# One weight unit of the last expert item loaded in thirteen transfers instead of one

## The chip, the cores and the metric

The kernel runs on one core of one Trainium2 chip. Its engines are TensorE (PE, with its weight loads shown apart as PEld), VectorE (DVE), ScalarE (ACT), GpSimd (POOL) and SyncE (SP). SP issues nearly all transfers from the chip's memory (HBM) into the on-chip memory (SBUF, 128 partitions); sixteen DMA engines carry them out. The metric is the device time of one execution in microseconds, the median of several runs.

## The reference

The reference is a decoder trunk of two layers over 256 tokens of width 1024 in float32. Each layer has a token mixer (two attention branches and their projections) and a channel mixer. The channel mixer of the second layer is the part this case is about: eight SwiGLU experts, of which each token uses the two with the highest router scores.

```
x = x + token_mixer(x, ...)
h = rms_norm(x, ffn_norm[l])
if l % 2 == 0: x = x + swiglu(h, dense_w_gate_up[l // 2], dense_w_down[l // 2])
else:          x = x + moe_swiglu(h, router_w, expert_w_gate_up, expert_w_down)   # y += gate[e] * swiglu(h, w_gu[e], w_down[e])
```

An expert has a gate-and-up weight of 1024 x 5632 and a down weight of 2816 x 1024, 34.6 MB together. All eight are read once per execution, so the experts' stage moves 277 MB.

## The kernel before

The mixer of layer 0, the dense feed-forward and the mixer of layer 1 come first. Then the tokens are routed and the experts follow as eight items (0 to 7), one expert each. An item gathers its tokens' rows into groups of 32 slots (three groups for most items, two for item 7, by `GROUPS_OF`, line 58) and multiplies them by the expert's weights.

An expert's weights are cut into 24 units (`PER_ITEM`, line 75). A unit is 128 partitions x 2816 float32, so a partition's row has 11264 bytes and a unit 1.44 MB. An item has two halves c = 0 and c = 1; a half has eight units of gate and up (`gate_up_e`, its matmuls at line 1274) and four units of down (`down_block`, line 1307). There are 192 units, numbered by `gu_no` and `dn_no` (lines 80 to 90) in the order in which they are used. Item 7 has the gate-and-up units 164 to 171 (c = 0) and 176 to 183 (c = 1), item 6's last down units 172 to 175 lie between them, and item 7's down units 184 to 191 end the row. Unit 170 is the seventh gate-and-up unit of item 7, first half.

The units go through twelve slots of SBUF in turn (`SLOTS`, line 76). The list `units` (line 490) gives each slot its place: slots 4, 5, 0 and 1 are called m_unit, the other eight s_unit, so a trace's `s_unit` or `m_unit` tells which slot a transfer filled. Unit n is in slot n mod 12; unit 170 is in slot 2, an s_unit.

SP issues the units in number order with `load` (line 710): it waits until TensorE has let go of the unit that was in the slot twelve units earlier (`e_used`, incremented by the unit's last matmul), then starts one transfer of all 128 partitions that increments the slot's semaphore `unit_in` by 16 when it has landed. TensorE waits for that semaphore before the first matmul of the unit (`gate_up_unit`, line 1208, and `down_unit`, line 1218). The transfers of one issuing queue are worked off in order by each DMA engine.

At the end TensorE multiplies unit 191, adds the rows of the last item back to their tokens (`spread_rows`, line 1290), VectorE adds them to the residual (line 2143), and SP writes the output in two transfers (line 755).

Near the program's start ScalarE issues four small loads of norm gains (lines 1402 and 1405), with 16, 16, 6 and 4 rows of 128 float32, and later two stores of 128 rows of 4096 bytes each (line 1677). They are the only transfers of ScalarE's queue.

Of the kernel before, what the change touches and what calls it, by code (L numbers as in the profile page):

```python
# [35 lines left out]
NEXP, TOPK = 8, 2  # L36
# [35 lines left out]
E_UNIT = STRIPS * 2 * PIECE  # L72
E_BLOCKS = E_UNIT // QUARTER
DN_UNITS = KT_D * STRIPS // E_BLOCKS
PER_ITEM = PIECES * (KT_E + DN_UNITS)
SLOTS = 12
assert KT_D * STRIP == PIECE and E_BLOCKS * DN_UNITS == KT_D * STRIPS


def gu_no(i, c, b):  # L80

    return KT_E * c + b if i == 0 else PER_ITEM * i + 12 * c + b - DN_UNITS


def dn_no(i, c, u):

    if c:
        return PER_ITEM * (i + 1) + u + (KT_E - DN_UNITS if i < NEXP - 1 else -DN_UNITS)
    return PER_ITEM * i + 2 * KT_E + u


def packed_experts(gate_up, down):
# [3 lines left out]
    d = down.reshape(e, STRIPS, PIECES, KT_D, STRIP, STRIPS, QUARTER).transpose(0, 2, 3, 5, 1, 4, 6)  # L96
    d = d.reshape(e, PIECES, DN_UNITS, E_BLOCKS, P, QUARTER).transpose(0, 1, 2, 4, 3, 5)
    return np.ascontiguousarray(np.concatenate([g.reshape(e, -1, P, E_UNIT), d.reshape(e, -1, P, E_UNIT)], 1))
# [88 lines left out]
def late_no(i, at, more=0):  # L187
    return i * PER_ITEM + (at + more)


def landed(n):
    return 16 * (n // SLOTS + 1)


def late_landed(i, at):
    return i * (16 * PER_ITEM // SLOTS) + 16 * (at // SLOTS + 1)

# [70 lines left out]
def trunk(nc, a, out, h_rows):  # L268
# [77 lines left out]
    with ExitStack() as ctx:  # L346
# [3 lines left out]
        def sem(name):  # L350
            return ctx.enter_context(nc.semaphore(name))
# [138 lines left out]
        units = [in_mix[3], in_mix[2], in_split[0], in_split[1], in_mix[1], in_mix[0]] + in_split[2:]  # L490
# [57 lines left out]
        d_turned = sem("d_turned")  # L548
        d_y = sem("d_y")
        unit_in = [sem(f"unit{r}_in") for r in range(SLOTS)]  # L550
        e_used = sem("e_used")
        gu_done = sem("gu_done")
        e_silu = sem("e_silu")
# [65 lines left out]
        def _(sp):  # L619
# [71 lines left out]
            def first_free(n):  # L691

                if n == 0:
                    filled_("yT", DEPTH - 1, 1, 1)
                elif n == 1:
                    for t in range(NT):
                        for b in range(2):
                            filled_("br", DEPTH - 1, 1, t, b)
                elif n in (2, 3):
                    sp.wait_ge(split, NU + n - 3)  # L700
                elif n == 4:
                    t_ = tile["mT", DEPTH - 1, 1, 1]
                    sp.wait_ge(drained[t_.bank], t_.done)
                    sp.dma_start(g_row, a["ffn_norm"][DEPTH - 1].partition_broadcast(P)).then_inc(g_row_in, 16)
                elif n == 6:
                    sp.wait_ge(used, used_count[U["wo", DEPTH - 1, 1]])
                elif n == 9:
                    filled_("wo", DEPTH - 1, 1, 1)

            def load(n, e, place):  # L710

                if n < SLOTS:
                    first_free(n)
                else:
                    sp.wait_ge(e_used, n + 1 - SLOTS)
                sp.dma_start(units[n % SLOTS][:, :], a["experts"][e, place]).then_inc(unit_in[n % SLOTS], 16)  # L716

            def load_gate_up(i, c, e):
                for b in range(KT_E):
                    load(gu_no(i, c, b), e, KT_E * c + b)  # L720

            def load_down(i, c, e):
                for u in range(DN_UNITS):
                    load(dn_no(i, c, u), e, PIECES * KT_E + DN_UNITS * c + u)
# [14 lines left out]
            def load_late(i, e):  # L739

                for at in range(PER_ITEM):
                    sp.wait_ge(e_used, late_no(i, at, 1 - SLOTS))
# [18 lines left out]
        def _(pe):  # L761
# [446 lines left out]
            def gate_up_unit(i, c, b):  # L1208

                if isinstance(i, int):  # L1210
                    n = gu_no(i, c, b)
                    pe.wait_ge(unit_in[n % SLOTS], landed(n))
                    return units[n % SLOTS]
                at = KT_E * c + b
                pe.wait_ge(unit_in[at % SLOTS], late_landed(i, at))
                return units[at % SLOTS]
# [36 lines left out]
            def gate_up_e(i, c):  # L1253

                first = isinstance(i, int) and i + c == 0
                for b in range(KT_E):
                    unit = gate_up_unit(i, c, b)
                    if first and b % 2 == 0:
                        pe.wait_ge((first_act, first_dve)[b // 2 % 2], b // 4 + 1)
                    for g in range(groups_of(i)):  # L1260
                        if first:
                            if b == 0 and g == 2:
                                pe.wait_ge(first_dve, 1)
                        elif b == 0:
                            pe.wait_ge(hid_done, stage_ahead(i, c, g))
                            if c == 0 and g == 0 and ordinary(i):
                                if i > 1:
                                    pe.wait_ge(rows_added, 2 * (i - 1))
                            if c == 0:
                                pe.wait_ge(eT_set, groups_before(i) + (g + 1 - GROUPS))  # L1270
                        for gu in range(2):
                            for q in range(STRIPS):
                                at = (2 * q + gu) * PIECE
                                last = pe.matmul(ps[2 * g + gu][strip(q), 0:PIECE], eT[:, g, STRIP * b:STRIP * (b + 1)],  # L1274
                                                 unit[:, at:at + PIECE], start=b == 0, stop=b == KT_E - 1, skip_group_check=True)
                        if b == KT_E - 1 and g < groups_of(i) - 1:
                            last.then_inc(gu_done, 1)
                    last.then_inc(e_used, 1)
                    if c == 1 and b == 1 and isinstance(i, int) and i < NEXP - 1:
                        if i == 0:  # L1280
                            pe.wait_ge(meta_next, 1)
                        else:
                            pe.wait_ge(y_out, groups_before(i))
                        places(i + 2)
# [76 lines left out]
            n = 2 * GL - FIRST_GAINS  # L1361
# [1021 lines left out]
def build(nc, shapes):  # L2383

    args = {n: nc.dram_tensor(f"in_{n}_dram", s, F32, kind="ExternalInput").ap() for n, s in shapes.items()}
    out = nc.dram_tensor("out_dram", (1, T, D), F32, kind="ExternalOutput").ap()
    h_rows = nc.dram_tensor("h_rows_dram", (T, D), F32, kind="Internal").ap()
    trunk(nc, args, out, h_rows)
# [15 lines left out]
```

## Time and profile before

| what | value |
|---|---|
| median of 3 runs (lowest, highest) | 1231.0 us (1230.82, 1231.1) |
| span of the profiled execution | 1231.4 us |
| TensorE busy in it | 1195.9 us (97%) |
| unit transfers in it | 192, 1408 KB each |
| bytes moved per us while units stream | about 422 GB/s |
| last unit landed | 1218.4 us |

The span runs from the first to the last instruction of the execution that the profiler recorded, which is 0.4 us above the median of the timed runs. Times inside the execution are microseconds from the start of the span. A busy TensorE is not TensorE at its peak, since the ends of matmuls are modelled, so what it waits for is read from the idle time that stands in brackets behind an instruction.

### The profile page before, as it was taken

The numbers are of one execution on the slowest core, as the hardware profiler recorded it, in microseconds if no ns is written. First come the engines' busy times: TensorE is split into PE (matmuls) and PEld (weight loads), VectorE is DVE, ScalarE is ACT, GpSimd is POOL, SyncE is SP. The second block draws the span as 40 slices with busy tenths as digits, with TensorE's granted clock in tenths as the row PEclk, the third lists the DMA queues.
The fourth block names the chain that finished last, engine by engine and source line by source line (L and its number), as shares of the span: only waits on it lengthen the run. The fifth ranks groups of instructions, "written<-read, shape, count | busy, mean of one in ns | idle before, by whom it ended". The sixth has DMA issues, their size and how long they took to land.

```text
span 1231.4 us, 27855 instructions
## 1 busy us (share of the span) xinstructions
PE 1195.9 (97%) x12520; PEld 802.7 (65%) x12520; DVE 445.9 (36%) x756; ACT 381.3 (31%) x640; POOL 71.8 (6%) x85
## 2 busy tenths in 40 slices
PE   9999999999999999999999999999997999999976
PEld 7877788888889877787566645644553445445533
DVE  4776665644446676665111101210211012101001
ACT  6698846443337598842000000000000000000000
POOL 0520000000001420000000000000000000000000
PEclk9999999999999999999999999999999999999999
DMA  8643544755445643579999999999999999999993
GB/s 277 222 137 104 171 171 140 239 201 175 150 157 190 212 136 103 172 260 419 425 422 423 421 422 420 423 422 422 423 423 420 423 420 423 423 420 423 423 423 144
DMA packets 73775, 376.31 MB, mean 306 GB/s; under 512 B 7370, under 2 KB 11124, under 8 KB 49076
## 3 DMA queue, kind: packets, MB, share of 16 engines
q1 hardware_dynamic: 72416, 371.04, 77.0%
q8 instruction: 101, 1.65, 0.5%
q0 software_dynamic: 864, 2.36, 0.5%
q10 hardware_dynamic: 372, 1.07, 0.2%
q14 instruction: 22, 0.18, 0.0%
HBM read 372.35 MB, written 2.10 MB: 304 GB/s over the span
## 4 chain that ended last, share of the span: by engine, by line
PE 84%; DMA 12%; ACT 2%; SPq 1%; DVE 1%; issue 1%; DVEq 0%; ACTq 0%
PE ps L1274 26%; PE ps L1307 13%; PE ps L780 12%; PE ps L782 12%; PE ps L781 12%; DMA m_unit<-in_experts_dram 8%; DMA s_unit<-in_experts_dram 3%; PE ps L1290 1%; PE ps L912 1%; PE ps L965 1%; SPq L716 1%; PE ps L905 1%; PE ps L901 1%; PE ps L938 1%; ACT w_hi L1420 1%
## 5 line engine op out<-in xcount | busy, mean ns | idle before, releaser
L1274 PE MATMUL ps<-s_unit,eT 128*32 128x352 f32 x3936 | 300.7, 459 | 5.6 <-DMA s_unit<-in_experts_dram 5.6
L1274 PEld LDWEIGHTS ps<-s_unit,eT 128*32 128x32 f32 x3936 | 138.3, 110 | 155.4 <-issue 111.7
L1763 DVE TENSOR_TENSOR w_lo<-raw,w_hi 128x2048 fp32r<-128x2048 f32 (+3 forms) x93 | 197.1, 2125 | 110.9 <-ACT w_hi L1420 110.3
L1420 ACT CAST w_hi<-raw 128x2048 fp32r<-128x2048 f32 (+3 forms) x93 | 165.5, 1783 | 120.1 <-PE ps L782 105.3
L780 PE MATMUL ps<-w_hi,hT_hi 128*128 128x512 f32 (+1 forms) x464 | 179.8, 387 | 1.7 <-DVE w_lo L2039 0.9
L782 PE MATMUL ps<-w_hi,hT_lo 128*128 128x512 f32 (+1 forms) x464 | 176.5, 380 | 0.0
L781 PE MATMUL ps<-w_lo,hT_hi 128*128 128x512 f32 (+1 forms) x464 | 175.9, 379 | 0.0
L1708 ACT ACTIVATE e_act<-ps 128x352 f32<-128x352 f32 x42 | 19.5, 463 | 500.1 <-PE ps L1274 500.1
L1307 PE MATMUL ps<-s_unit,hidT 128*32 128x256 f32 x1936 | 119.0, 383 | 3.7 <-DMA s_unit<-in_experts_dram 3.7
L1274 PE MATMUL ps<-m_unit,eT 128*32 128x352 f32 x1440 | 110.8, 459 | 5.6 <-DMA m_unit<-in_experts_dram 5.5
L2187 DVE TENSOR_TENSOR e_act<-e_act,ps 128x352 f32<-128x352 f32 x42 | 21.2, 504 | 258.0 <-ACT e_act L1708 256.9
L1307 PE MATMUL ps<-m_unit,hidT 128*32 128x256 f32 x1760 | 110.0, 380 | 4.6 <-DMA m_unit<-in_experts_dram 4.5
L780 PEld LDWEIGHTS ps<-w_hi,hT_hi 128*128 128x128 f32 x464 | 87.2, 188 | 16.6 <-DVE w_lo L1763 1.3
L1307 PEld LDWEIGHTS ps<-s_unit,hidT 128*32 128x32 f32 x1936 | 69.4, 111 | 43.8 <-DMA s_unit<-in_experts_dram 6.1
L782 PEld LDWEIGHTS ps<-w_hi,hT_lo 128*128 128x128 f32 x464 | 87.1, 188 | 16.2
L781 PEld LDWEIGHTS ps<-w_lo,hT_hi 128*128 128x128 f32 x464 | 87.3, 188 | 14.6
L1307 PEld LDWEIGHTS ps<-m_unit,hidT 128*32 128x32 f32 x1760 | 65.4, 110 | 46.2 <-issue 5.8
L1274 PEld LDWEIGHTS ps<-m_unit,eT 128*32 128x32 f32 x1440 | 52.4, 110 | 60.8 <-issue 36.6
L2169 DVE STREAM_TRANSPOSE eT<-h_scaled 128x256 f32<-128x256 f32 x18 | 6.7, 419 | 138.0 <-PE ps L1274 138.0
L2365 POOL DMA_INDIRECT h_scaled<-h_rows_dram,rows_next x18 | 17.3, 961 | 512.7 <-DVE mix L2154 509.3
L1722 ACT ACTIVATE h_scaled<-ps,mix 128x256 f32<-128x256 f32 x21 | 8.7, 472 | 116.9 <-PE ps L1307 116.9
L1410 ACT COPY mix<-ps 128x384 f32<-128x384 f32 (+2 forms) x80 | 37.2, 512 | 12.6 <-PE ps L938 10.5
(221 smaller groups left out, 1159.2 us busy)
## 6 DMA issues: line engine op xcount, KB each, us to landing
s_unit<-in_experts_dram SPq DMA_DIRECT2D x128, 1408.0 KB, 30.8
m_unit<-in_experts_dram SPq DMA_DIRECT2D x64, 1408.0 KB
raw<-in_w_in_dram SPq DMA_DIRECT2D x28, 1024.0 KB, 5.4
raw<-in_dense_w_gate_up_dram SPq DMA_DIRECT2D x20, 1024.0 KB, 5.2
raw<-in_dense_w_down_dram SPq DMA_DIRECT2D x9, 1024.0 KB, 4.9
raw<-in_w_out_dram SPq DMA_DIRECT2D x8, 1024.0 KB, 4.9
raw<-in_w_in_dram SPq DMA_DIRECT2D x8, 672.0 KB, 4.6
raw<-in_w_branch_a_dram SPq DMA_DIRECT2D x4, 1024.0 KB, 5.0
```

What stands on the lines that cost most here:

```text
L716: sp.dma_start(units[n % SLOTS][:, :], a["experts"][e, place]).then_inc(unit_in[n % SLOTS], 16)
L780: pe.matmul(out_, l_hi, w_hi[q][:, cols], start=first, stop=False, skip_group_check=True)
L781: pe.matmul(out_, l_hi, w_lo[q][:, cols], start=False, stop=False, skip_group_check=True)
L782: return pe.matmul(out_, l_lo, w_hi[q][:, cols], start=False, stop=final, skip_group_check=True)
L1274: last = pe.matmul(ps[2 * g + gu][strip(q), 0:PIECE], eT[:, g, STRIP * b:STRIP * (b + 1)], unit[:, at:at + PIECE], start=b == 0, stop=b == ...
L1307: last = pe.matmul(ps[bank][strip(s), at:at + QUARTER], hidT[c][:, g, STRIP * k:STRIP * (k + 1)], unit[:, blk * QUARTER:(blk + 1) * QUARTE ...
L1410: act.copy(dst, src).then_inc(drained[t_.bank], 1)
L1420: act.copy(w_hi[u % SPLIT][:, 0:SIZE[u]], raw[u % RAW][:, 0:SIZE[u]]).then_inc(hi_ready, 1)
L1708: act.activation(e_act[:, g, :], ps[2 * g][:, 0:PIECE], ACT.Silu).then_inc(e_silu, 1)
L1763: dve.tensor_tensor(w_lo[q][:, 0:m], raw[u % RAW][:, 0:m], w_hi[q][:, 0:m].bitcast(F32), ALU.subtract).then_inc(split, 1)
L2187: dve.tensor_tensor(e_act[:, g, :], e_act[:, g, :], ps[2 * g + 1][:, 0:PIECE], ALU.mult).then_inc(hid_done, 1)
L2365: pool.indirect_dma_start(x_rows[:, g, :], None, h_quarters, bass.IndirectOffsetOnAxis(rows_next[:, g:g + 1], 0)).then_inc(rows_in, 16)
```

## The change

For unit 170 alone (`BY_EIGHT`), SP issues twelve transfers of 8 partitions each, for partitions 0 to 95 in order, and then one of 32 partitions for 96 to 127. The twelve count on a semaphore of their own, `eights_in`, and the last one on the slot's `unit_in`. TensorE waits for both before unit 170. The bytes, their source and their place are the same.

```diff
+BY_EIGHT, EIGHTS = (NEXP - 1) * 24 + 2, 12
+        eights_in = sem("eights_in")
                     sp.wait_ge(e_used, n + 1 - SLOTS)
-                sp.dma_start(units[n % SLOTS][:, :], a["experts"][e, place]).then_inc(unit_in[n % SLOTS], 16)
+                if n == BY_EIGHT:
+                    for p in range(0, EIGHTS * 8, 8):
+                        sp.dma_start(units[n % SLOTS][p:p + 8, :], a["experts"][e, place, p:p + 8, :]).then_inc(eights_in, 16)
+                p = EIGHTS * 8 if n == BY_EIGHT else 0
+                sp.dma_start(units[n % SLOTS][p:, :], a["experts"][e, place, p:, :]).then_inc(unit_in[n % SLOTS], 16)
                     pe.wait_ge(unit_in[n % SLOTS], landed(n))
+                    if n == BY_EIGHT:
+                        pe.wait_ge(eights_in, 16 * EIGHTS)
```

On SP, around unit 170, the program before issues this. `m_unit2_64` is the slot of unit 169, `s_unit0_66` that of unit 170, `s_unit1_67` that of unit 171, and an ISA row is a wait or a register instruction.

```order
L716 DMA m_unit2_64<-in_experts_dram 128x2816
L716 ISA
L716 DMA s_unit0_66<-in_experts_dram 128x2816
L716 ISA
L716 DMA s_unit1_67<-in_experts_dram 128x2816
```

At the same place the changed program issues the following, of which the last two of the twelve small transfers are shown, then the one of 32 partitions.

```order
L720 DMA s_unit0_66<-in_experts_dram 8x2816
L720 ISA
L720 DMA s_unit0_66<-in_experts_dram 8x2816
L722 ISA
L722 DMA s_unit0_66<-in_experts_dram 32x2816
L722 ISA
L722 DMA s_unit1_67<-in_experts_dram 128x2816
```

One transfer and its register row have become thirteen of each, ahead of unit 171 and all that follow it in SP's queue; nothing else of SP is moved.

On TensorE, the first matmul of unit 170 stands before as follows, with what it waits for in brackets.

```order
L1274 MATMUL ps3<-m_unit2_64,eT_77 32x352 x4
L1274 MATMUL ps0<-s_unit0_66,eT_77 32x352 [waits unit2_in]
L1274 MATMUL ps0<-s_unit0_66,eT_77 32x352 x3
L1274 MATMUL ps1<-s_unit0_66,eT_77 32x352 x4
L1274 MATMUL ps2<-s_unit0_66,eT_77 32x352 x4
```

And in the changed program:

```order
L1282 MATMUL ps3<-m_unit2_64,eT_77 32x352 x4
L1282 MATMUL ps0<-s_unit0_66,eT_77 32x352 [waits eights_in,unit2_in]
L1282 MATMUL ps0<-s_unit0_66,eT_77 32x352 x3
L1282 MATMUL ps1<-s_unit0_66,eT_77 32x352 x4
L1282 MATMUL ps2<-s_unit0_66,eT_77 32x352 x4
```

The order of TensorE's instructions is the same; that one matmul waits for a second semaphore.

## Rows read from the trace of the kernel before

**Rows 1.** The chain that ended last, its end: start us, us, what.

```profile
1182.31 36.10 DMA s_unit<-in_experts_dram
...
1218.45 4.48 PE ps L1307 x46
```

**Rows 2.** Stretches of the span: busy us of each engine, granted clock, DMA share, GB/s.

```profile
core 0: us, PE busy (x) PEld busy (x) DVE busy (x) ACT busy (x) POOL busy (x), PEclk, DMA share, GB/s
...
1180.00:1200.00 20.00, 15.74 (x220) 7.33 (x216) 2.13 (x4) 0.93 (x2) 0.00 (x0) 1.00 1.01 422
1200.00:1206.00 6.00, 6.00 (x116) 3.82 (x112) 3.08 (x7) 0.00 (x0) 0.00 (x0) 1.00 0.67 281
1206.00:1214.00 8.00, 6.99 (x127) 3.69 (x122) 0.00 (x0) 0.00 (x0) 0.00 (x0) 1.00 0.50 210
1214.00:1218.40 4.40, 2.32 (x42) 1.14 (x34) 0.00 (x0) 0.00 (x0) 0.00 (x0) 1.00 0.14 56
1218.40:1227.00 8.60, 6.42 (x78) 3.65 (x78) 2.07 (x4) 0.95 (x2) 0.00 (x0) 0.80 0.02 4
```

**Rows 3.** TensorE in order of time; in brackets the idle time before.

```profile
1146.85 5.02 PE L1274 MATMUL ps<-s_unit,eT 128*32 128x352 f32 x64
1152.78 7.17 PE L1307 MATMUL ps<-m_unit,hidT 128*32 128x256 f32 x121 [0.91 <-DMA m_unit<-in_experts_dram]
...
1176.37 2.57 PE L1274 MATMUL ps<-s_unit,eT 128*32 128x352 f32 x32 [0.80 <-DMA s_unit<-in_experts_dram]
1179.76 2.57 PE L1274 MATMUL ps<-m_unit,eT 128*32 128x352 f32 x32 [0.81 <-DMA m_unit<-in_experts_dram]
1183.15 2.57 PE L1274 MATMUL ps<-m_unit,eT 128*32 128x352 f32 x32 [0.81 <-DMA m_unit<-in_experts_dram]
1186.53 2.57 PE L1274 MATMUL ps<-s_unit,eT 128*32 128x352 f32 x32 [0.81 <-DMA s_unit<-in_experts_dram]
...
1213.53 2.79 PE L1307 MATMUL ps<-s_unit,hidT 128*32 128x256 f32 x46 [0.58 <-DMA s_unit<-in_experts_dram]
1218.45 4.48 PE L1307 MATMUL ps<-s_unit,hidT 128*32 128x256 f32 x46 [2.13 <-DMA s_unit<-in_experts_dram]
```

**Rows 4.** The page's first part: busy time and instructions of TensorE.

```profile
PE 1195.9 (97%) x12520; PEld 802.7 (65%) x12520; DVE 445.9 (36%) x756; ACT 381.3 (31%) x640; POOL 71.8 (6%) x85
```

**Rows 5.** The page's DMA queues: packets, MB, share of 16 engines' span.

```profile
q8 instruction: 101, 1.65, 0.5%
...
q10 hardware_dynamic: 372, 1.07, 0.2%
```

**Rows 6.** DMA issues: source, queue, count, KB each, us to landing.

```profile
h_rows_dram<-h_scaled ACTq DMA_DIRECT2D x2, 512.0 KB, 9.5
...
mix<-in_attn_norm_dram ACTq DMA_DIRECT2D x1, 8.0 KB, 2.4
mix<-in_ffn_norm_dram ACTq DMA_DIRECT2D x1, 8.0 KB
mix<-in_mla_cq_norm_dram ACTq DMA_DIRECT2D x1, 3.0 KB
mix<-in_mla_ckv_norm_dram ACTq DMA_DIRECT2D x1, 2.0 KB
```

**Rows 7.** SP's line 716 from 1090 to 1190: ns min/median/max, and time to landing.

```profile
L716 SPq FUSED_REGOPS  x28: 37/37/42, 1090.5 to 1182.2; - x28
L716 SPq MOVE s_unit<-in_experts_dram x20: 29/29/37, 1090.6 to 1182.2; - x20
L716 SPq DMA_DIRECT2D s_unit<-in_experts_dram x20: 333/494/6344, 1090.7 to 1182.3; - x20
...
DMA to landing us min/median/max: 29.0/33.2/37.3
```

**Rows 8.** SP in order of time around the issue of units 170 and 171.

```profile
1105.20 3.88 SPq L716 DMA_DIRECT2D m_unit<-in_experts_dram  x2
1112.30 3.88 SPq L716 DMA_DIRECT2D s_unit<-in_experts_dram  x2
1119.71 0.33 SPq L716 DMA_DIRECT2D m_unit<-in_experts_dram  x1
```

## The prediction

> **What bounds the kernel now.** I read the end of the chain of waits first, since only what moves its last piece moves the time. It ends in a unit transfer that was issued at 1182.31 and took 36.10 us to land, and behind it stand 4.48 us of matmuls and the closing steps [rows 1]. A unit in mid-stream comes every 3.385 us (TensorE starts at 1179.76, 1183.15, 1186.53), of which TensorE works 2.57 and waits 0.81 for the transfer [rows 3]. So transfers set the pace, and the 36 us are a queue of ten to eleven units (36.10 / 3.385).
>
> The second view is the table by stretches, because a mean rate hides how the sixteen DMA engines differ. Until 1200 their share is 1.01 at 422 GB/s. From 1206 to 1214 it is 0.50 at 210 GB/s, in a stretch where units are still on the way [rows 2]. That is eight engines at work and eight that are done. The early eight end, on the mean, at 1200 + (0.67 - 0.50) x 2 x 6 = 1202.0; the late eight at 1214 + 0.14 x 2 x 4.4 = 1215.2. The late eight are thus 13.2 us behind, and every unit lands when they bring their part. Half the rate with half the engines also says that an engine doesn't get faster when others rest: 26 GB/s each, before and in the tail.
>
> Why they are behind is an estimate: 101 packets of program code take 0.5% of sixteen engines' span, or 0.005 x 16 x 1231.4 / 101 = 0.98 us each [rows 5], and TensorE has 2 x 12520 instructions to be fetched [rows 4]. All 101 on eight engines would be 12.3 us for each, near the 13.2.
>
> **The change part by part.** *Which engines carry a small transfer.* ScalarE's queue shows it. It has 372 packets [rows 5]: two stores of 128 rows [rows 6] make 256, the four gain loads 16 + 16 + 6 + 4 = 42 rows, which leaves 74 completions. Sixteen for each transfer would be 96; 4 x 16 + 6 + 4 is 74. So a load of six rows was done by six engines and one of four rows by four. A transfer of 8 partitions then uses eight engines with one row each, and that of 32 all sixteen with two rows each. Unit 170 gives eight engines 12 + 2 = 14 rows and the other eight 2, where all had 8: six rows more, six rows fewer.
>
> *What six rows are worth.* A row is 3.385 / 8 = 0.423 us, so 6 x 0.423 = 2.54 us. For the engines that lose six rows this is 2.54 us earlier from unit 170 to the end, since queues are worked off in order and stay full; for the others it is 2.54 us later.
>
> *Completions.* Each small transfer adds one to its eight engines. No row prices a completion. The mean packet of ScalarE's queue, rows included, is 0.002 x 16 x 1231.4 / 372 = 0.11 us [rows 5], so twelve cost 0 to 1.3 us; I take 0.1, as they are the smallest packets of that mean.
>
> *SP.* Twelve more issues at 0.333 + 0.037 + 0.029 us [rows 7] are 4.8 us. SP issued unit 170 at 1112.30 and 171 some 3.5 us later, and was free again until 1119.71 [rows 8]. So 171 is issued about 1.3 us late and 172 on time. Units take 29 to 37 us to land [rows 7], and the early eight still have 13 us less than that, some 20 us, in their queue. Cost nothing; without that cover it would be 1.3.
>
> *The added wait.* It is in front of a matmul behind which TensorE's whole remaining work is queued. If the early eight carry the rows, they have 13.2 - 2 x 2.54 = 8.1 us in hand over the others at unit 170, and the wait is over when the old one is: 0. If the late eight carry them, it is part of the 2.6 below.
>
> *Can TensorE follow?* At units 170 and 171 it is not waiting (5.02 us without idle time from 1146.85) [rows 3]. From there it must take up 2.54 us, from idle time alone: 0.91 at 1152.78, then 0.80, 0.81 and 0.81 up to 1183.15 are 3.33 [rows 3]. It has caught up well before the last units. The 2.13 us of idle time before the last unit then stay as they are, and move as a whole.
>
> *The granted clock.* The last unit's 46 matmuls took 4.48 us where the unit before took 2.79 [rows 3], at a mean granted clock of 0.80 [rows 2], so for a part of the time at the lower level, 1.2 GHz, after TensorE had worked only 2.32 of 4.40 us. If the moved idle time no longer draws the clock down, 1.69 us more come off; if it stays down longer, as much again could go on. I take 0.
>
> Sum where the early eight get the extra rows: 1231.4 - 2.54 = 1228.9 in the profiled execution, 0.4 above the median, so 1228.5 against 1231.0.
>
> **A rule weighed against this.** The rows show one engine per row for a small load [rows 5], but not which engines. "DMA: Bandwidth & Descriptors" of the Trainium skill (section on why a DMA increments its semaphore by 16) says that such a transfer takes the lowest-numbered ones. So the twelve use the same eight each time; whether those are the early or the late eight neither the rule nor a row tells.
>
> **The rivals.** *1. The late eight get the rows.* Speaks for it: nothing in the views tells the groups apart, and code may sit on the first engines as well as on the last. Then unit 170 and all behind it land 2.54 + 0.1 later, TensorE has no work to fill it with, and the time is 1231.0 + 2.6 = 1233.6. It needs only that most of the late engines are among the eight.
>
> *2. The late engines are not relieved: 1231.0.* In a unit of 128 partitions each engine fills its own eight partitions, and no row shows two engines with rows for neighbouring ones. If a group of partitions has an entry that passes one engine's 26 GB/s, the six rows that a late engine loses still go through the entry that it uses, and what it saves it waits: 2.54 - 2.54 = 0. A mix of early and late engines among the eight comes out between this and rival 1. "SBUF — State Buffer" of the Trainium skill (section Door 1: The DMA port swizzle) states such entries, four neighbouring partitions to a port of about 27 GB/s, and no run here shows it.
>
> *3. The small transfers crowd.* By the same mechanism the eight rows of one small transfer meet at two entries, four at each, and a row takes up to four times as long: 12 x 3 x 0.423 = 15.2 us on top of 2.6. Carried by the early eight, that overruns their 13.2 us by 4.6: 1235.6. It makes the kernel slower only where a row takes over 3.1 times as long, 1 + (13.2 - 2.6) / (12 x 0.423), and engines that are not in step meet less. Carried by the late eight it would start at once and could reach 1248.8.
>
> **How the numbers follow.** Early eight and full relief: 0.47. Rival 1: 0.24. Rival 2: 0.22. Rival 3: 0.07. The lean to the early eight over the late ones is a guess; no row carries it. The predicted time is that of the first, 1228.5. It is 0.203% under 1231.0, just beyond the 0.2% (2.46 us) that a measurement of this kernel can tell from no change, so I leave 0.05 of its 0.47 to no change: faster 0.42, same 0.22 + 0.05 = 0.27, slower 0.24 + 0.07 = 0.31. The likeliest case alone reaches from 1226.8 (clock kept up) to 1229.5. The range for eight times in ten goes from 1227.2 to 1235.0: it takes in rivals 1 and 2 and the completions at 1.3 us, and leaves out the crowding and the whole gain of the clock.
>
> **What would show it.** The stretch from 1206 to 1214 with its share of 0.50 should shorten at both ends: the early eight end near 1204.6 and the last landing comes near 1215.9. ScalarE's queue stays at 372 packets, SP's line shows twelve issues of 8 partitions with 0.333 us each, and TensorE's waits between 1152 and 1183 shrink by 2.5 in sum, with none for `eights_in`. If the eight are the late ones, a wait of about 1.3 us appears before unit 170 (1112.30 + 33.2 + 2.6 against 1146.85) and the last landing comes near 1221. If the rows crowd, the small transfers each take well over 3 us more to land than the one before. The prediction is wrong if the last landing has not moved, or has moved later.

## The result and the profile after

The changed kernel takes 1243.55 us in the median of four runs (1241.84 to 1243.97) against 1231.05 (1230.82 to 1231.31), a ratio of 1.010 with a 95% interval of 1.0087 to 1.0113. It is 12.5 us slower. The prediction said 1228.5, with a range up to 1235.0, so both its sign and its range were wrong.

The first view is the table by stretches of the span. Before, the rate was steady through the time in question, and [rows 2] continues it up to 1200:

```profile
1100.00:1180.00 80.00, 77.05 (x1176) 40.18 (x1172) 9.07 (x20) 3.52 (x8) 0.00 (x0) 1.00 1.01 422
```

After:

```profile
core 0: us, PE busy (x) PEld busy (x) DVE busy (x) ACT busy (x) POOL busy (x), PEclk, DMA share, GB/s
1100.00:1127.00 27.00, 27.00 (x428) 14.48 (x424) 6.10 (x12) 1.39 (x3) 0.00 (x0) 1.00 1.01 422
1127.00:1142.00 15.00, 13.76 (x204) 6.27 (x196) 0.00 (x0) 0.00 (x0) 0.00 (x0) 1.00 1.02 249
1142.00:1144.00 2.00, 0.87 (x12) 0.42 (x16) 0.00 (x0) 0.00 (x0) 0.00 (x0) 1.00 0.97 383
1144.00:1156.00 12.00, 5.58 (x56) 1.72 (x48) 0.00 (x0) 0.00 (x0) 0.00 (x0) 0.85 1.01 275
1156.00:1200.00 44.00, 39.29 (x552) 17.14 (x552) 2.97 (x8) 2.13 (x5) 0.00 (x0) 0.92 1.01 423
...
1221.00:1224.00 3.00, 2.08 (x40) 1.09 (x34) 0.00 (x0) 0.00 (x0) 0.00 (x0) 1.00 0.34 137
1224.00:1229.50 5.50, 4.37 (x76) 2.11 (x68) 0.00 (x0) 0.00 (x0) 0.00 (x0) 1.00 0.10 41
```

Read the last two columns together. From 1127 to 1156 all sixteen DMA engines are busy (share 1.01, 1.02), and yet they move 249 and 275 GB/s in place of 422. From 1156 on the rate is 423 again. A busy engine that moves less is one whose rows take longer. The stretch begins 17 us after unit 170 was issued, which is about when the first engines should come to it in their queues (the prediction put them at some 20 us), and it comes in two pieces, which fits the two groups of engines that are 13.2 us apart. The lost bytes are 15 x 173 + 2 x 39 + 12 x 147 = 4437 KB, or 10.5 us of the stream. Engines that had not yet come to the small transfers were slowed too: units 168 and 169, issued whole and ahead of them at 1103.5 and 1107.0, took 39.6 and 40.9 us to land, where [rows 7] has at most 37.3 and the same two units took 33.1 and 33.2 in a later run without the loss (e6). A unit lands with its slowest engine, and up to then that engine had only whole units to load.

The chain shows where this arrives. The last landing was at 1182.31 + 36.10 = 1218.41 [rows 1]; now it is at 1229.47.

```profile
1192.51 36.96 DMA s_unit<-in_experts_dram
1229.52 2.79 PE ps L1315 x46
```

The profiled executions add up as follows: the last landing is 11.06 us later, the last unit's matmuls take 2.79 us where they took 4.48 [rows 3], which is 1.69 less, and the steps behind them take 1.2 us more. That makes 10.6, the difference of the spans (1242.0 and 1231.4). The other 1.9 of the 12.5 lie in the choice of the execution: a run's time is some 1.8 us above its span (1243.82 and 1242.0 here), so the profiled execution of before was about 2.2 us above its median, and that of after 0.27.

TensorE in order of time shows the added waits. Before, units 168 to 171 ran without idle time:

```profile
1142.11 4.92 PE L1274 MATMUL ps<-m_unit,eT 128*32 128x352 f32 x64
1146.85 5.02 PE L1274 MATMUL ps<-s_unit,eT 128*32 128x352 f32 x64
```

After, units 168 and 169 wait 2.27 and 2.28 us and unit 170, in the third row, 5.39 us, which is 9.94 of the 10.5 us together:

```profile
1143.13 2.57 PE L1282 MATMUL ps<-m_unit,eT 128*32 128x352 f32 x32 [2.27 <-DMA m_unit<-in_experts_dram]
1147.98 3.88 PE L1282 MATMUL ps<-m_unit,eT 128*32 128x352 f32 x32 [2.28 <-DMA m_unit<-in_experts_dram]
1157.25 7.64 PE L1282 MATMUL ps<-s_unit,eT 128*32 128x352 f32 x64 [5.39 <-DMA s_unit<-in_experts_dram]
```

Behind these waits the granted clock is at the lower level for a part of the time (a mean of 0.85 from 1144 to 1156 and 0.92 from 1156 to 1200), and the 64 matmuls of units 170 and 171 take 7.64 us where they took 5.02. The DMA engines are busy all along from 1156 to 1209 and move 423 GB/s, so the stream lost nothing by it.

SP in order of time, where one issue of unit 170 stood [rows 8], then line 720 alone (ns min/median/max):

```profile
1110.55 8.79 SPq L720 DMA_DIRECT2D s_unit<-in_experts_dram  x12
1119.52 2.37 SPq L722 DMA_DIRECT2D s_unit<-in_experts_dram  x2
```

```profile
L720 SPq DMA_DIRECT2D s_unit<-in_experts_dram x12: 277/644/856, 1110.5 to 1118.5; - x12
```

And the queues, where ScalarE's q10 is what it was [rows 5], while SP's q1 has 72512 packets (72416 before):

```profile
q1 hardware_dynamic: 72512, 371.04, 76.7%
...
q10 hardware_dynamic: 372, 1.07, 0.2%
```

### The profile page after: what moved, and what is told of

It reads as the page before. It is cut to its first block, busy times and chain, and to the rows that moved or that the text cites. A ratio compares the mean times of both kernels' runs of the same rounds, so it can differ in the third digit from the quotient of the medians.

```text
span 1242.0 us, 27892 instructions
## 1 busy us (share of the span) xinstructions
PE 1198.7 (97%) x12520; PEld 778.2 (63%) x12520; DVE 446.3 (36%) x756; ACT 381.7 (31%) x640; POOL 70.3 (6%) x85
## 3 DMA queue, kind: packets, MB, share of 16 engines
q1 hardware_dynamic: 72512, 371.04, 76.7%
## 4 chain that ended last, share of the span: by engine, by line
PE 82%; DMA 12%; SPq 2%; ACT 2%; issue 1%; DVE 1%; DVEq 0%; ACTq 0%
PE ps L1282 26%; PE ps L786 12%; PE ps L788 12%; PE ps L787 12%; PE ps L1315 12%; DMA s_unit<-in_experts_dram 9%; DMA m_unit<-in_experts_dram 3%; SPq L722 2%; PE ps L1298 1%; PE ps L918 1%; PE ps L971 1%; PE ps L911 1%; SPq L720 1%; PE ps L907 1%; PE ps L944 1%
## 5 line engine op out<-in xcount | busy, mean ns | idle before, releaser
L1282 PE MATMUL ps<-s_unit,eT 128*32 128x352 f32 x3936 | 302.0, 462 | 10.5 <-DMA s_unit<-in_experts_dram 10.4
L1282 PEld LDWEIGHTS ps<-s_unit,eT 128*32 128x32 f32 x3936 | 126.7, 111 | 174.8 <-issue 154.6
L1315 PEld LDWEIGHTS ps<-s_unit,hidT 128*32 128x32 f32 x1936 | 66.9, 110 | 44.3 <-DMA s_unit<-in_experts_dram 5.7
L1315 PEld LDWEIGHTS ps<-m_unit,hidT 128*32 128x32 f32 x1760 | 60.6, 110 | 51.4 <-issue 7.5
L1282 PEld LDWEIGHTS ps<-m_unit,eT 128*32 128x32 f32 x1440 | 46.2, 110 | 69.8 <-issue 57.7
L1418 ACT COPY mix<-ps 128x384 f32<-128x384 f32 (+2 forms) x80 | 37.2, 511 | 12.5 <-PE ps L944 10.5
```

What stands on the lines that cost most here:

```text
L1315: last = pe.matmul(ps[bank][strip(s), at:at + QUARTER], hidT[c][:, g, STRIP * k:STRIP * (k + 1)], unit[:, blk * QUARTER:(blk + 1) * QUARTE ...
L1418: act.copy(dst, src).then_inc(drained[t_.bank], 1)
```

## The experiments

Four questions were put in turn: do neighbouring rows crowd, is it the number of transfers, where does an engine write, and how far does it spread.

**1. Far, near in SBUF, near in HBM, and sixteens.** Four kernels change only the twelve issues of unit 170. In `e1_far` a transfer's rows lie twelve apart on both sides; in `e2` they lie together in SBUF only, in `e3` in HBM only; `e4` has six transfers of 16 neighbours, so every engine has eight rows as before.

```diff
 e1  [p:p + 8, :]  ->  [p:EIGHTS * 8:EIGHTS, :]           (both sides, p in 0..11)
 e2  units [8 * p:8 * p + 8, :]    from rows [p:96:12]
 e3  units [p:96:12, :]            from rows [8 * p:8 * p + 8]
 e4  units [p:p + 16, :]           from rows [p:p + 16], six of them
```

> The twelve small transfers take partitions twelve apart (0, 12, ..., 84, then 1, 13, ...) in place of eight neighbours, at the source and in SBUF; count, size, semaphores and bytes are those of the changed kernel. Theory A, crowding of neighbours: the fall to 249 and 275 GB/s (1127 to 1142 and 1144 to 1156 in the changed kernel) is gone, the rate stays at 422, and what is left is the imbalance of six rows an engine: 1228.5 if the carriers are early engines, 1233.6 if some of them are late ones; the changed kernel's tail, with a DMA share of 0.10 (under two of sixteen engines) from 1224 to 1229.5, makes 1233.6 the likelier. Theory B, twelve small transfers and their completions are slow by themselves: the rate falls as before and the time is about 1243.

> Small transfers of eight neighbouring partitions in SBUF, filled from rows twelve apart in HBM, so unit 170's rows are permuted and the output is not the reference's. Theory A1, neighbours share an entry into SBUF: the rate falls to 250 to 280 GB/s for some 25 us and the time is 1240 to 1244. Theory A2, rows next to each other in HBM slow the reads: no fall, and the time of the run with partitions twelve apart, 1228 to 1234. Theory B: about 1243, as in every run with twelve small transfers.

> The opposite: eight rows that are neighbours in HBM go to partitions twelve apart in SBUF, so unit 170's rows are permuted and the output is not the reference's. Theory A1 (entry into SBUF): no fall of the rate, 1228 to 1234. Theory A2 (reads from HBM): the fall is there, 1240 to 1244. Theory B: about 1243.

> Six transfers of 16 neighbouring partitions in place of twelve of 8, then the one of 32. Every engine gets one row of each, so no engine has more rows than another. Theory A (crowding of neighbours): all sixteen engines meet at four groups of four partitions, the rate falls and the time is 1235 to 1243 though the rows are even. Theory C, the loss comes from the uneven rows alone: 1231, as before. Theory B: half as many small transfers, about 1237.

Measured: e1 1245.81 us (ratio 1.0116, 1.0099 to 1.0133), e2 1242.09 (1.0091, 1.0071 to 1.0111), e3 1244.72 (1.0112, 1.0090 to 1.0135), e4 1240.21 (1.0076, 1.0055 to 1.0096). All four fall to the same rate as after, 221 to 230 GB/s between 1130 and 1135. Neighbourhood as I drew it is not the cause, and with even rows (e4) 9 of the 12.5 us remain, so uneven rows aren't the main cause either. What was left at this point was that small transfers cost by themselves; that reading was to fall as well.

**2. Own rows, columns, thirty-twos, and one dealt transfer.** These take the number of transfers and of completions apart from the rows.

```diff
 e5  for p in range(8):   units[p::8, :]  from rows [p::8]                  (16 rows, one per engine)
 e6  for p in range(8):   units[:, p * w:p * w + w], w = E_UNIT // 8        (128 short rows)
 e7  for p in 0, 32, 64, 96:  units[p:p + 32, :]
 e8  one transfer:  units[:, :]  from  rows.rearrange("(r k) c -> k r c", k=16)
```

> Unit 170 in eight transfers of 16 partitions, each taking every eighth partition (p, p + 8, ...), so that every engine moves just the rows of the one transfer of before, to the same places in the same order; only the number of transfers (8) and of completions (128 in place of 16, 112 more) is another. Theory B1, each completion costs (after: 96 more, 10.5 us of the stream lost, 0.11 us each): 112 x 0.11 = 12 us, 1242 to 1244 us. Theory B2, each transfer costs, however many engines serve it (10.5 / 12 = 0.9 us): 7 us, 1237 to 1239 us. Theory B3, what costs is a transfer of one row per engine (the six sixteens lost 9 us, 1.5 us each): 9 to 12 us, 1240 to 1243 us. Theory D, the cost is in which rows are read or written at the same moment (none of the four slow kernels kept an engine on its own rows): no loss, 1230.5 to 1231.5 us.

> Unit 170 in eight transfers of all 128 partitions, each an eighth of the columns (rows of 1408 bytes, 8 per engine and transfer): also 112 completions more and 8 transfers, but 8 rows per engine to a completion. B1: 1242 to 1244 us. B2: 1237 to 1239 us. B3: no loss but for what short rows cost, 1230.5 to 1233 us. D: as B3, 1230.5 to 1233 us.

> Unit 170 in four transfers of 32 neighbouring partitions, two rows per engine each; 48 completions more. B1: 48 x 0.11 = 5 us, 1235 to 1237 us. B2: 4 x 0.9 = 3.5 us, 1233.5 to 1235.5 us. B3: no loss, 1230.5 to 1231.5 us. D: a loss like that of the sixteens, 1238 to 1241 us, as an engine is on other rows than its own here too.

> Unit 170 in one transfer of 128 partitions, no completion more, but the rows of HBM are dealt: partition 8k + r takes row 16r + k, so that neighbouring engines read neighbouring rows at the same moment (the values in the unit are permuted, so the last expert's sums are others). B1, B2 and B3: no loss, 1230.5 to 1231.5 us. D with its cause in HBM: a loss of several us, 1235 to 1241 us; D with its cause in SBUF: no loss.

Measured: e5 1240.83 us (ratio 1.0090, 1.0054 to 1.0126), e6 1230.62 (1.0008, 0.9997 to 1.0019), e7 1240.76 (1.0083, 1.0063 to 1.0103), e8 1242.93 (1.0107, 1.0083 to 1.0130). One stretch of e6 and then of e8, columns as above:

```profile
1145.00:1150.00 5.00, 4.93 (x68) 1.98 (x64) 0.10 (x1) 0.47 (x1) 0.00 (x0) 1.00 1.01 425
```

```profile
1145.00:1150.00 5.00, 2.62 (x36) 0.94 (x32) 0.00 (x0) 0.00 (x0) 0.00 (x0) 1.00 1.01 221
```

Eight transfers with 112 completions more cost nothing that can be told from zero (e6, at most 0.19%), and one transfer with none more costs as much as twelve (e8). So theories B1, B2 and B3 all fall: neither transfers, nor completions, nor one row per engine is the price. e6 had another dip, 262 GB/s from 1130 to 1135, but at a share of 0.65: a third of the engines' time was without work, while SP stood up to 9.26 us in one issue. It did not reach the end; which engines were idle the view doesn't tell.

**3. Streams of one pattern.** A kernel with nothing but loads repeats each pattern, alone among straight units and then in every unit. Each round starts when the one ahead has landed. The core of it, shortened:

```diff
+for n in range(16):
+    for d, s in one(k, n, dealt if n == 6 else straight):     # rounds 0 to 12; in 13 to 17 every n
+        sp.dma_start(d, s).then_inc(*by(n))
+begin(k)                                                       # wait until all have landed
```

> Only loads: 18 rounds of 16 units (16 x 1408 KB; 54.7 us each at the 422 GB/s of before, some 3 us more until the last lands), each begun when the one ahead has landed; nothing is computed, so its time as a whole says nothing. Rounds 0 to 12 have one other unit (the seventh) among straight ones: 0 straight; 1 dealt (partition 8k + r from row 16r + k); 2 own rows (eight transfers p, p + 8, ...); 3 eight sixteens; 4 sixteen eights; 5 four thirty-twos; 6 two halves of 64; 7 eight column pieces; 8 one row on (one straight transfer, from one row later in HBM); 9 a block on (eight rows later); 10 every second (partition 64k + r from row 2r + k); 11 one of 8 and one of 120; 12 straight. Rounds 13 to 17 have all units so: dealt, a block on, every second, halves, thirty-twos. The runs so far cleared the counts of transfers and completions (columns lost nothing) and charge the dealt transfer. Theory D (which rows of HBM are read at the same moment): rounds 1, 3, 4, 5 and 10 some 4 to 10 us longer than round 0, 8 and 9 not, and 13, 15 and 17 slow all along (1.5 to 1.9 times). Theory F (any transfer but 128 neighbouring rows to 128 partitions is slow): rounds 1 to 6, 10 and 11 longer, 8 and 9 not. Theory G (a change of pattern costs, as the engines' streams fall out of step in HBM): 8 and 9 longer too, and 13 to 17, where all units are alike, near the time of 0 but for their start.

SP's rows, one line for each round; the first start of a line less that of the line ahead is the length of a round. Lines 353 and 358 are the rounds with one unit dealt and in own rows, 363 to 378 those with one in sixteens, eights, thirty-twos and halves, 388 to 398 those one row on, one block on and every second, and 408 a straight one:

```profile
L353 SPq DMA_DIRECT2D s_unit<-in_experts_dram x16: 327/540/2902, 60.1 to 79.9; - x16
L358 SPq DMA_DIRECT2D s_unit<-in_experts_dram x23: 328/589/2904, 120.5 to 141.9; - x23
L363 SPq DMA_DIRECT2D s_unit<-in_experts_dram x23: 323/432/4836, 180.6 to 202.9; - x23
L368 SPq DMA_DIRECT2D s_unit<-in_experts_dram x31: 288/361/7874, 245.4 to 275.3; - x31
L373 SPq DMA_DIRECT2D s_unit<-in_experts_dram x19: 327/458/2896, 321.5 to 342.2; - x19
L378 SPq DMA_DIRECT2D s_unit<-in_experts_dram x17: 327/496/11338, 382.1 to 399.2; - x17
L383 SPq DMA_DIRECT2D s_unit<-in_experts_dram x23: 327/446/3555, 442.2 to 465.8; - x23
L388 SPq DMA_DIRECT2D s_unit<-in_experts_dram x16: 328/484/2902, 499.6 to 519.3; - x16
L393 SPq DMA_DIRECT2D s_unit<-in_experts_dram x16: 328/476/2903, 556.4 to 576.0; - x16
L398 SPq DMA_DIRECT2D s_unit<-in_experts_dram x16: 327/665/18276, 613.1 to 674.6; - x16
...
L408 SPq DMA_DIRECT2D s_unit<-in_experts_dram x16: 328/540/4213, 779.5 to 801.3; - x16
L413 SPq DMA_DIRECT2D s_unit<-in_experts_dram x16: 544/606/8824, 836.3 to 876.6; - x16
```

A straight round takes 56.8 us. Longer than that are: dealt 3.6, own rows 3.3, sixteens 8.0 (245.4 - 180.6 = 64.8), eights 19.3, thirty-twos 3.8, halves 3.3, one of 8 with one of 120 5.2. Columns are 0.6 longer, one row on and a block on 0.0. The streams of one pattern (us, POOL busy, clock, DMA share, GB/s), in order all dealt, all a block on, all every second, all halves, all thirty-twos:

```profile
885.00:935.00 50.00, 0.00 (x0) 1.00 1.01 220
955.00:990.00 35.00, 0.00 (x0) 1.00 1.01 427
1100.00:1400.00 300.00, 0.00 (x0) 1.00 0.13 54
1460.00:1520.00 60.00, 0.00 (x0) 1.00 1.01 216
1570.00:1630.00 60.00, 0.00 (x0) 1.00 1.02 222
```

Straight units from another place of HBM are fast, and a stream of two halves, which reads the same bytes in the same order, is at half rate throughout. That speaks against D (order in HBM) and G (a change of pattern). F stands, but says only that a unit in one straight piece is fast. "Every second" was a case apart: written with an outer dimension of two, it ran on two engines (share 0.13 of sixteen, and 54 GB/s are twice 27), so its 47.6 us extra say nothing on the order.

The sizes point at the places in SBUF that are written. If there are sixteen, each as fast as one engine, and half of them are in use at a time, a unit takes 6.8 us in place of 3.4: 3.4 more, as halves, thirty-twos, dealt and own rows show (3.3 to 3.8). A quarter makes 10.2 more (sixteens 8.0), an eighth 23.7 (eights 19.3). Theory H came out of this: an engine that writes at another engine's place shares that place's rate with it.

**4. An engine and its place.** Again loads only. The first three patterns load half a unit, 64 rows, by eight transfers of 8 partitions. Each of these is taken to be served by the same eight engines, as in the prediction, which gives those eight as many rows as in a whole unit. What differs is whether the rows go where these engines write in a unit of 128 anyway.

```diff
+own_eights     u[p:p + 29:4, :]   for p in 0, 1, 2, 3, 32, 33, 34, 35
+next_eights    u[p:p + 8, :]      for p in 0, 8, ..., 56
+upper_eights   u[p:p + 29:4, :]   for p in 64, 65, 66, 67, 96, 97, 98, 99
+own_fours      u[0:32, :]         from rows "(k r) c -> k r c" (k = 8) [:, 0:4, :]
+upper_fours    u[64:96, :]        from the same rows
+other_rows     u[:, :]            from rows [0:256:2]
```

> Only loads again, 11 rounds of 16 units; its time as a whole says nothing. Streams of halves, of thirty-twos and dealt ones ran at half rate, 216 to 221 GB/s, whatever rows of HBM they read, straight units one row or one block on at full rate. Theory H: the writes meet. "SBUF — State Buffer" of the Trainium skill (Door 1: The DMA port swizzle) has 16 ports, partitions 4c to 4c + 3 and 4c + 32 to 4c + 35 on one; by "DMA: Bandwidth & Descriptors" (The descriptor swizzle) each engine fills one port in a transfer of 128. Rounds 0 and 7 straight. One half unit among straight ones (64 rows, eight transfers of 8 partitions): 1 own (p, p + 4, ... below 64, each engine at its port), 2 neighbours (two ports at a time), 3 upper (p, p + 4, ... above 64, each engine at a port that another fills). H: 1 like round 0 (54 to 57 us), 2 and 3 over 3 us longer. Theory I, several small transfers of single rows cost in any place: 1 to 3 alike, 3 us or more longer. 4 and 5: one unit of 32 rows from HBM rows of four in eight, four rows to each of eight engines, to partitions 0 to 31 (4) or 64 to 95 (5): H: 4 shorter than 5; else alike. 6: one unit from every second row of HBM, 128 partitions: H as round 0, theory D (order in HBM) longer. 8, 9, 10: all units as in 4, 5, 6. H: eight engines at 26 GB/s, 205 to 215 GB/s in 8 and 9, 420 in 10; D: 10 at half rate.

SP's first starts, from the round of own eights to that of upper fours, and of a straight round (line 366):

```profile
L336 SPq DMA_DIRECT2D s_unit<-in_experts_dram x23: 328/623/2904, 60.2 to 81.4; - x23
L341 SPq DMA_DIRECT2D s_unit<-in_experts_dram x23: 295/430/3992, 116.8 to 138.4; - x23
L346 SPq DMA_DIRECT2D s_unit<-in_experts_dram x23: 328/623/4082, 180.6 to 202.2; - x23
L351 SPq DMA_DIRECT2D s_unit<-in_experts_dram x16: 328/540/5718, 240.7 to 258.6; - x16
L356 SPq DMA_DIRECT2D s_unit<-in_experts_dram x16: 327/474/4517, 295.6 to 315.1; - x16
...
L366 SPq DMA_DIRECT2D s_unit<-in_experts_dram x16: 327/476/5368, 409.1 to 430.8; - x16
L371 SPq DMA_DIRECT2D s_unit<-in_experts_dram x16: 662/662/695, 465.8 to 476.9; - x16
```

Own eights: 56.6 us, a straight round (56.7). Neighbours: 63.8. Upper: 60.1. Eight small transfers of single rows are free in one place and cost 7.1 and 3.4 us in two others, with as many rows, transfers and completions; own and upper also read their rows of HBM in the same steps of four. That own eights are free bears out the eight engines: with others, their rows would have gone astray too. One unit of own fours took 54.9, of upper fours 56.7. In the round of neighbours the rate fell to this:

```profile
139.00:148.00 9.00, 0.00 (x0) 1.00 1.05 151
```

The other eight engines carried none of those rows. Free, they alone would have moved the 211 GB/s of eight engines, so they were held up too. Last, the streams of all own fours, all upper fours and all other rows:

```profile
470.00:490.00 20.00, 0.00 (x0) 1.00 0.50 211
500.00:520.00 20.00, 0.00 (x0) 1.00 0.50 212
535.00:570.00 35.00, 0.00 (x0) 1.00 1.01 427
```

Upper fours alone are as fast as own fours (212 and 211 GB/s, eight engines at 26). So a foreign place isn't slow; it is slow when the engine that always writes there is at work too. And other rows of HBM make no difference (427): D falls for good. "SBUF — State Buffer" of the Trainium skill (Door 1: The DMA port swizzle) puts partitions 4c to 4c + 3 and 4c + 32 to 4c + 35 on one port, and "DMA: Bandwidth & Descriptors" (The descriptor swizzle) gives each port to one engine in a transfer of 128; the own eights were chosen by these two, and the rounds agree. By this map halves, thirty-twos and own rows fill eight places at a time, sixteens four and eights two, as the sizes of experiment 3 asked for; which places a dealt unit fills at a time no run shows.

**5. The same in the kernel.** Two versions of unit 170 that load only its partitions 0 to 63, by eight transfers of 8.

```diff
 e11  for p in (0, 1, 2, 3, 32, 33, 34, 35):  units[p:p + 32:4, :]     (35:67:4 ends at 63)
 e12  for p in range(0, 64, 8):               units[p:p + 8, :]
```

> Unit 170: its partitions 0 to 63 alone, by eight transfers of 8 partitions four apart (p, p + 4, ..., p + 28 for p = 0 to 3 and 32 to 35), each engine at the port that it fills in a transfer of 128 by theory H; partitions 64 to 127 are not loaded (704 KB less). H: no loss, the engines that carry the last rows have as many as before: 1229 to 1231.5 us, and the DMA rate falls only by the rows left out. I (small transfers of single rows cost in any place): 5 to 10 us lost, 1236 to 1241 us.

> The same half of unit 170 by eight transfers of 8 neighbouring partitions (0 to 7, 8 to 15, ...), as many rows, transfers and completions on each engine as in the one with own ports, the upper 64 partitions left out too. H: two ports at a time, so the stream is held up as in after: two thirds of its 11 us, 1236 to 1241 us. I: as the one with own ports, whatever that is.

Measured: own ports 1229.54 us (ratio 0.9982, 0.9972 to 0.9993), neighbours 1235.99 (1.0037, 1.0021 to 1.0054), 6.45 us apart. The stretch of own ports, then of neighbours:

```profile
1130.00:1135.00 5.00, 5.00 (x80) 2.48 (x76) 0.00 (x0) 0.00 (x0) 0.00 (x0) 1.00 0.99 419
```

```profile
1130.00:1135.00 5.00, 5.00 (x76) 2.29 (x72) 0.00 (x0) 0.00 (x0) 0.00 (x0) 1.00 1.02 239
```

That is theory H in the kernel itself. (The 1.6 us below before hold half a unit less to load.) It would also explain the first experiment, though no run tests that part: rows twelve apart go to eight different places, but each of them has its own engine at work.

**6. One engine, two, four.** With eight engines astray all sixteen were slow. Two kernels of loads count down.

```diff
 e13  seventh and eighth unit: u[q:q + 1, :]      own / next engine's / an upper engine's place
 e14  u[q:q + 2, :]  u[q:q + 5:4, :]  u[q:q + 4, :]  u[q:q + 13:4, :]
      two engines to one place, two to two, four to one, four to four
```

> Only loads, five rounds of 16 units; its time as a whole says nothing. Rounds 0 and 4 are straight. In rounds 1 to 3 the seventh and eighth unit are not loaded whole: each is eight transfers of one partition, so one engine moves 8 rows for each and the others go on to the ninth unit. Round 1: partitions 0 to 3 and 32 to 35, the port that this engine fills in a straight unit. Round 2: partitions 4 to 7 and 36 to 39, the port of one other engine. Round 3: 80 to 83 and 112 to 115, the port of one of the upper eight. Theory H asks for a slowdown in rounds 2 and 3 and none in round 1 (424 GB/s while the queue is full). Theory J1, only the two engines that meet at the port share its rate: 14 engines at 26 GB/s and two at half, some 395 GB/s for about 13.5 us. Theory J2, a port that two engines want holds up all sixteen: near half rate, 220 to 300 GB/s, for that long.

> Only loads, six rounds of 16 units; its time as a whole says nothing. Rounds 0 and 5 are straight. In rounds 1 to 4 the seventh and eighth unit are each eight small transfers, so the engines that serve them have 8 rows for each, as in a straight unit, and the others go on to the ninth. Round 1: two neighbouring partitions, two engines to the port of one third engine. Round 2: two partitions four apart, two engines to the ports of two others. Round 3: four neighbours, four engines to the port of one other. Round 4: four partitions four apart, four engines to the ports of four others. With one engine only the two that met at the port slowed down (395 to 403 GB/s); with eight all sixteen did. Theory K1, all are held up once a port has three streams or more: rounds 1 and 3 fall to 150 to 300 GB/s, rounds 2 and 4 keep 12 and 8 engines at full rate, 370 and 316 GB/s. Theory K2, what counts is how many engines write where others do, wherever: 2 and 4 fall as deep as 1 and 3, round 4 to under 260 GB/s. Theory K3, nothing spreads, each row only shares its port: 370 GB/s (12 free) or more in rounds 1 and 2, 300 GB/s or more in 3 and 4.

One engine, at the next engine's place, then at an upper one's (us, POOL busy, clock, share, GB/s):

```profile
139.00:152.00 13.00, 0.00 (x0) 1.00 1.02 402
...
201.00:214.00 13.00, 0.00 (x0) 1.00 1.01 401
```

Two to one place, two to two, four to one, four to four:

```profile
83.00:98.00 15.00, 0.00 (x0) 1.00 1.02 286
...
152.00:163.00 11.00, 0.00 (x0) 1.00 1.01 209
...
216.00:236.00 20.00, 0.00 (x0) 1.00 1.02 110
...
292.00:303.00 11.00, 0.00 (x0) 1.00 1.01 213
```

One engine astray fits J1: two engines at half, fourteen at full rate, 14 x 26.4 + 2 x 13.2 = 396, and 401 and 402 were measured. At its own place, in the first of these rounds, the rate stayed at 424 to 433. Two engines astray, each at another engine's place, are enough for half the rate of all sixteen (209, where twelve free engines alone would move 317), and four make it no worse (213). K1 and K3 fall. K2 holds in that the loss spreads from the second engine on, but the number of engines astray doesn't set its depth: two at one place leave 286, two at two places 209, and four at one place 110. Nor does the number of streams that meet at a place, as three (two to one) leave more than two (two to two). What sets the depth, and how the other engines are held up, no run shows. "DMA: Bandwidth & Descriptors" of the Trainium skill (Back-pressure in remote DMA) tells of transfers between cores that a filled port clogs the way of other engines that share it; these loads within one core look like that, except that one engine alone did not do it.

## Why the prediction was wrong

*Which engines carry a small transfer.* Right in number: q1 has 72512 packets, 96 more than the 72416 in the trace of before, and 96 is 12 x 8 completions.

*Six rows, 2.54 us.* This is the step that failed. It took a row at 0.423 us wherever an engine carries it. The row has that price only where no one else writes: in e11, at the engines' own places, the rate stayed at 419 GB/s and the time at 1229.54 us. In after the small transfers cost the whole stream 10.5 us. The prediction had the pieces in its third rival: rows that meet at the entry of a group of partitions, 12 x 3 x 0.423 = 15.2 us. Three things put it at 0.07. It let the engines that carry the rows pay alone, so that the early ones' 13.2 us would cover most of it; the runs show that engines without these rows pay as well (units 168 and 169 in after, 151 GB/s in e10, 209 in e14), and then there is no cover. It held that engines out of step meet less; an engine that goes to another's place meets its owner in any case. And it counted the crowd within one transfer alone, not the owners, and rows twelve apart (e1) did not help. That its upper end of 1248.8 us takes in the 1243.55 measured bears nothing out: it came from carriers that wait alone. The sign named for it, small transfers that land over 3 us apart, can't be read, as the trace has no landing for them.

*The early or the late eight.* Neither: the tail reads as a mix. From 1224 to 1229.5 a share of 0.10 is 1.6 engines, from 1221 to 1224 0.34 is 5.4. Two late engines that carried twelve rows more than the six others would end 12 x 0.423 = 5.1 us behind them, and 5.5 is what the table has. With even rows (e4) the last landing came at 1188.37 + 37.71 = 1226.08, 3.4 earlier than in after. This is read from the shares of chosen stretches; no run tested it.

*Completions.* The small value was right: 112 of them cost nothing to be told from zero in e6.

*SP.* Mis-sized: 8.79 us for the twelve issues in place of 4.8, as one took 0.644 us in the median and not 0.333. (Its 1.3 us for unit 171 also left out the thirteenth issue: 13 x 0.399 less 3.55 is 1.6.) It cost nothing, as said: the share stayed at 1.01 or above up to 1142, while the issues were late.

*The added wait.* Foretold as 0, measured 5.39 at unit 170 and 2.27 and 2.28 at units 168 and 169, the stream's loss as TensorE sees it.

*TensorE follows.* It had no earlier landing to follow; its waits grew. The 2.13 us of idle time before the last unit did not move as a whole either: they are 0.57 in after.

*The granted clock.* Taken as 0; the last unit ran in 2.79 us, and the stretch from 1218.40 at 0.80 [rows 2] has no counterpart (0.99 from 1229.5 to 1238). The 1.69 us did come off between the two profiled executions, but that the change took them off isn't shown: the last unit took 2.79 us behind a wait of 0.56 to 0.81 in the traces of e1 to e8, e11 and e12 as well, slow or not. The 4.48 and 2.13 seem to belong to the one execution profiled before.

*Span and time.* The prediction set the span of 1231.4 beside the median time and called it 0.4 above. A time has 1.8 us more than its span, so that execution was about 2.2 above the median.

## What to carry to other kernels

Where all DMA engines stream, ask of every transfer not only how many rows an engine gets but where in SBUF it writes them: here a load of 128 partitions in one piece, its rows in order, kept each engine at a place of its own, and one in halves, thirty-twos or eights did not; one piece with its rows dealt was as slow (e8). Two engines astray were enough to halve the rate of all sixteen, and an engine that takes over another's rows has to write at the other's place, so cutting a transfer differently is no way to shift work from late engines to early ones. If a unit must be cut, cut its columns: that cost nothing measurable (e6).

## What was not expected of the hardware

- A stream of two halves of 64 partitions moves 216 GB/s and one of whole units 427, from the same bytes in the same order.
- Half a unit in eight transfers of 8 partitions cost 0 us four apart (p, p + 4, ..., at the engines' own places), 7.1 us as neighbours and 3.4 us in the upper half.
- One engine at another's place leaves 401 GB/s, as if only those two slowed down; two engines at two such places slow others too (209 GB/s).
- Cutting is dear in issues as well: back to back, twelve transfers of 8 partitions took SP 0.644 us each where a whole unit takes 0.333 at the least.
